# A bound of three on the scatters under way in a PEER block

### What is the reference?

```python
s_top, i_top = lax.top_k(scores, PEER_TOPK)              # 8 heads, 16 picks a head
best, pos = lax.top_k(cand, PEER_TOPK)
expert_idx = jnp.take_along_axis(cand_idx, pos, axis=-1)  # of 128 x 128 experts
gates = jax.nn.softmax(best, axis=-1).astype(h.dtype)
...
u = expert_u[i_blk]
vv = expert_v[i_blk]
act = jax.nn.gelu(jnp.einsum('td,tkd->tk', h_blk, u), approximate=False)
return jnp.einsum('tk,tkd->td', act * g_blk, vv)
```

### What does the change do?

Three semaphores in place of one per block take turns over the scatters in the order of issue. From the fourth scatter on, each waits for the landing of the scatter three places ahead. The wait at the start of a head is then needed only where the head before it is of the same block, and names the two other scatters that may still be under way. The wait ahead of the first load of gates counts the three semaphores. The dealing is as it was.

```diff
+IN_FLIGHT = 3
...
-        scattered = [sem(f"scattered{b}") for b in range(DENSE)]
+        scattered = [sem(f"scattered{i}") for i in range(IN_FLIGHT)]
...
                 b, h, k = CELLS[cell]
+                if cell >= IN_FLIGHT:
+                    pool.wait_ge(scattered[cell % IN_FLIGHT], 16 * (cell // IN_FLIGHT))
                 if k % HEAD_PICKS == 0:
                     pool.wait_ge(scat_ready, PH * b + h + 1)
-                    if h >= 1:
-                        pool.wait_ge(scattered[b], 16 * HEAD_PICKS * h)
+                    if h >= 1 and CELLS[cell - 1][0] == b:
+                        for i in range(1, IN_FLIGHT):
+                            pool.wait_ge(scattered[(cell - i) % IN_FLIGHT], 16 * ((cell - i) // IN_FLIGHT + 1))
                 nc.gpsimd.indirect_dma_start(out=gate_cells,
                                              out_offset=bass.IndirectOffsetOnAxis(ap=scat_idx[:, b, k:k + 1], axis=0),
-                                             in_=scat_gate[:, b, k:k + 1], in_offset=None).then_inc(scattered[b], 16)
+                                             in_=scat_gate[:, b, k:k + 1], in_offset=None).then_inc(scattered[cell % IN_FLIGHT], 16)
...
                 if u == 0:
-                    for b in range(DENSE):
-                        sc.wait_ge(scattered[b], 16 * NPICK)
+                    for i in range(IN_FLIGHT):
+                        sc.wait_ge(scattered[i], 16 * len(range(i, NPICK * DENSE, IN_FLIGHT)))
```

### Where does the old version spend its time?

One profiled execution on the slowest core, in us unless ns is written; L12 is line 12 of the kernel. 1 busy time (PEld: TensorE's weight loads), 2 busy tenths in 40 slices (PEclk: granted clock), 3 DMA queues, 4 the chain that ended last, 5 costly groups with the idle time before them and its releaser, 6 DMA issues.

```text
span 1790.4 us, 25762 instructions
## 1 busy us (share of the span) xinstructions
PE 1771.2 (99%) x9402; PEld 1504.8 (84%) x9402; DVE 1257.2 (70%) x2436; ACT 746.1 (42%) x1257; POOL 1037.1 (58%) x771
## 2 busy tenths in 40 slices
PE   9999999999999999999999999999999999999998
PEld 6777768888888888888899999998788888888886
DVE  5434252111678999998877777772799989988886
ACT  5734463222243323233466666653433333333331
POOL 6432413435243367677877777766688877777310
PEclk9999999999999999999999999999999999999999
DMA  5765542325222334434344545445999999999971
GB/s 186 251 212 168 159 143 92 107 89 195 75 95 83 111 125 160 153 133 156 117 155 151 169 148 170 150 162 199 367 384 377 391 391 391 386 365 362 373 266 71
DMA packets 189967, 368.69 MB, mean 206 GB/s; under 512 B 27905, under 2 KB 109953, under 8 KB 189714
## 3 DMA queue, kind: packets, MB, share of 16 engines
q1 hardware_dynamic: 101216, 209.74, 33.8%
q10 hardware_dynamic: 53810, 89.90, 14.1%
q0 software_dynamic: 34816, 67.41, 10.3%
HBM read 305.96 MB, written 61.01 MB: 205 GB/s over the span
## 4 chain that ended last, share of the span: by engine, by line
PE 87%; POOL 6%; DMA 2%; issue 2%; ACT 2%; DVE 1%; ACTq 0%; DVEq 0%; POOLq 0%
PE bank L563 24%; PE bank L567 24%; PE bank L566 24%; PE bank L930 12%; POOL gate_scratch L521 6%; DMA gate_scratch<-scat_gate,scat_idx 1%; DMA x<-in_x 1%; PE bank L846 1%; PE bank L699 1%; PE bank L726 1%; PE bank L712 1%; PE bank L770 0%; PE bank L779 0%; PE bank L606 0%; DMA gates<-gate_scratch 0%
## 5 line engine op out<-in xcount | busy, mean ns | idle before, releaser
L521 POOL DMA_INDIRECT gate_scratch<-scat_gate,scat_idx x384 | 451.8, 1177 | 163.6 <-issue 81.6
L471 POOL TENSOR_TENSOR w_lo<-stage,w_hi 128x1024 fp32r<-128x1024 f32 (+1 forms) x105 | 247.9, 2381 | 375.8 <-ACT w_hi L1013 341.5
L1013 ACT ACTIVATE w_hi<-stage 128x1024 fp32r<-128x1024 f32 (+1 forms) x284 | 292.4, 1042 | 194.0 <-PE bank L567 172.4
L563 PE MATMUL bank<-x_hi,w_lo 128*128 128x512 f32 (+1 forms) x864 | 336.3, 389 | 1.0 <-issue 0.6
L567 PE MATMUL bank<-x_hi,w_hi 128*128 128x512 f32 (+1 forms) x864 | 334.5, 387 | 0.0
L566 PE MATMUL bank<-x_lo,w_hi 128*128 128x512 f32 (+1 forms) x864 | 334.4, 387 | 0.0
L563 PE MATMUL bank<-w_hi,wt_lo 128*128 128x512 f32 x768 | 298.8, 389 | 2.3 <-DVE wt_lo L1869 2.3
L567 PE MATMUL bank<-w_hi,wt_hi 128*128 128x512 f32 x768 | 298.8, 389 | 0.0
L566 PE MATMUL bank<-w_lo,wt_hi 128*128 128x512 f32 x768 | 298.8, 389 | 0.0
L1617 DVE TENSOR_TENSOR w_lo<-stage,w_hi 128x1024 fp32r<-128x1024 f32 x178 | 216.7, 1221 | 67.5 <-ACT w_hi L1013 67.0
L508 POOL DMA_INDIRECT gat<-in_expert_v,eidx x128 | 147.5, 1153 | 101.2 <-DVE bank L1601 71.1
(11 more groups left out here) (287 smaller groups left out, 3131.5 us busy)
## 6 DMA issues: line engine op xcount, KB each, us to landing
stage<-in_expert_uT SPq DMA_DIRECT2D x128, 512.0 KB, 3.7
stage<-in_expert_v SPq DMA_DIRECT2D x128, 512.0 KB, 7.3
stage<-in_mix_stream SPq DMA_DIRECT2D x84, 512.0 KB, 3.6
gate_scratch<-zeros SPq DMA_DIRECT2D x32, 768.0 KB, 7.3
act<-activation_scratch ACTq DMA_DIRECT2D x32, 768.0 KB, 11.8
gates<-gate_scratch ACTq DMA_DIRECT2D x32, 768.0 KB, 19.4
activation_scratch<-act_out_a ACTq DMA_DIRECT2D x64, 256.0 KB, 2.0
activation_scratch<-act_out_b ACTq DMA_DIRECT2D x64, 256.0 KB
```

Of the source, the lines that this page charges most:

```text
L471: nc.gpsimd.tensor_tensor(w_lo[:, slot, 0:width], stage[:, slot % STAGE, 0:width], w_hi[:, slot, 0:width], ALU.subtract).then_inc(split_do ...
L521: nc.gpsimd.indirect_dma_start(out=gate_cells, out_offset=bass.IndirectOffsetOnAxis(ap=scat_idx[:, b, k:k + 1], axis=0), in_=scat_gate[:, ...
L563: ins = mm(dst, l_lo, r_hi, start=first, stop=False)
L1013: act_f(w_hi[:, slot, 0:width], stage[:, slot % STAGE, 0:width], ACT.Copy).then_inc(hi_done, 1)
```

### How fast was the old version?

| what | value |
|---|---|
| time, median of 3 runs | 1790.59 us (1790.4 to 1791.08) |
| the profiled execution: time, span | 1792.14 us, 1790.4 us |
| busy: PE (TensorE), DVE (VectorE), ACT (ScalarE), POOL (GpSimd) | 1771.2, 1257.2, 746.1, 1037.1 us |
| chain that ended last, by engine | PE 87%, POOL 6%, DMA 2%, issue 2% |
| the 384 scatters on POOL | 451.8 us busy, first at 631.3, last at 1250.0 us |
| their idle time before, by releaser | issue 81.6, PE L930 40.3, landing of scatters 26.8, PE L567 11.9 us |
| granted clock of TensorE | 1.0 |

### Faster or slower?

The edit cost 3.7% of the run time.

The kernel after takes 1856.6 us (median of 8 runs, 1853.4 to 1864.08), the kernel before 1791.98 us in the same comparison: ratio 1.0367, 95% interval 1.035 to 1.0384. The change costs some 65 us.

What follows compares the result with a forecast made beforehand. The prediction took GpSimd's scatters, up to the last landing, to set the value stage's start; 0.15 us on 216 paired scatters adds 32 us, less some 4 us of slack, +28 us, giving 1818 us, range 1793 to 1865.

Steps and rivals of the forecast that it cites:

- GpSimd's scatters set the start of the value stage, and TensorE cannot win back a late start: End of paired stage: last landing releases the gates' first load; TensorE idles only 2.3 us, so 1 us later costs about 1.
- The new wait bites when a landing is slow, beside the large loads: Scatters: three places are 4.3 us, so the wait is mostly met, except when a landing beside large loads is slow.
- The estimate of 0.8 us from a landing to the scatter that waited for it: GpSimd's bounded scatters: some 0.8 us more was estimated between a landing and the start of the next scatter.
- 0.15 us a scatter: Paired stage: added wait per scatter, taken below the computed +0.24 us because the 6.43 us landing came from the busiest stretch.
- the prediction's own formula: Paired scatters: max(4.3, landing + 0.8) over four landings gave a mean of 5.0 instead of 4.3, or +0.24 us a scatter.
- 32 us were counted: Paired stage: 0.15 us on each of 216 paired scatters was to add 32 us, before subtracting slack.
- Some 4 us of slack in the paired stage to subtract: GpSimd in the paired stage has hardly any slack; some 4 us taken off the 32 us, leaving +28 us.
- The early scatters are dealt loosely and absorb theirs: Scatters before the paired ones: dealt more loosely, they should absorb their added waits, so nothing was counted for them.
- The strongest way to the other side, landings that stay under 3.5 us: With three under way, waits are always met before GpSimd is ready; time stays 1791 us; within 0.2% given 0.17.

### Why was the prediction right in direction and too small?

The main cause of the outcome: a scatter may now start only when the one three places ahead has landed, and beside the 512 KB loads of expert weights a landing often takes longer than three issues of GpSimd (3.8 to 4.6 us). GpSimd therefore waits 70.5 us more between its 384 scatters (234.1 us idle in place of 163.6), the last one starts 61.75 us later, and TensorE stands idle for 67.3 us in place of 2.3 before the value stage, because the gates' first load waits for the last landing. With eight allowed under way in place of three the kernel took 1789.59 us, and with the loads cut to 8 KB but the bound of three kept 1795.26 us, against 1856.6 us as changed.

The forecast was 1818 us, 27 us more than before; the kernel took 65 us more. The chain of causes was right. Two terms of the sum failed: the added wait of a scatter was set at 0.15 us, where 0.27 us was measured, and the waits of the early scatters were set at nothing. Point by point:

- *GpSimd's scatters set the start of the value stage, and TensorE cannot win back a late start.* Right: TensorE's added wait of 65.0 us is the growth of the span (65.6 us) to within 1 us.
- *The new wait bites when a landing is slow, beside the large loads.* Right: the slow landings on the chain took 3.85 to 7.99 us while loads ran, and all took 2.12 to 2.13 us once they had stopped. With light loads the bound added 16.1 us between the first scatter and the last, with full ones 64.2 us. The estimate of 0.8 us from a landing to the scatter that waited for it was right, too (0.74 us).
- *0.15 us a scatter.* This is the main term that was mis-sized. Four landings of the kernel before gave +0.24 us as the mean of the larger of 4.3 us and the landing plus 0.8 us; the prediction cut that to 0.15 because the slowest of the four, 6.43 us, came from the busiest stretch. (A fifth landing on that chain, 3.49 us at 1146.81 us, would have made the mean +0.20.) Measured from 900 to 1200 us, inside the paired stage (in which TensorE forms the activations of expert tiles in pairs), it is +0.27 us (1.75 against 1.49 us a scatter). A slow landing was no exception there: at least 80 of 170 took more than 3.5 us, up to 7.16 us. With these 170 landings the prediction's own formula gives +0.20 us; the 0.07 us that is left is not explained. On all 216 scatters of the paired products 32 us were counted. They took 48.5 us longer (376.8 us from the first to the one after the last, in place of 328.3), or 0.22 us each, as the last of them ran after the loads had stopped.
- *Some 4 us of slack in the paired stage to subtract.* No run shows it by itself. The measured added time is what is left after any slack.
- *The early scatters are dealt loosely and absorb theirs.* Wrong, and the second term that failed: up to 900 us the kernel after has sent 144 scatters, the one before 151, and from the first scatter to the first one of the paired products it takes 16.4 us longer (290.9 in place of 274.5 us). With the bound left off the first 160 scatters the kernel took 1846.73 us, 9.9 us less than with it. That it is less than 16.4 us fits the traces, in which a scatter that is sent later meets less traffic, but was not tested.
- *The strongest way to the other side, landings that stay under 3.5 us.* They do so once the loads have stopped, in the last 67 us before the value stage (2.1 us); beside the loads about half do.

In the two traces the 155 early scatters add 16.4 us, the 216 of the paired products 48.5 us, and the last 13 take 0.7 us less: 64.2 us from the first scatter to the last, where the forecast had 28. The mechanism held; the sizes of two terms did not. The measured time lies inside the stated range, 1793 to 1865 us, only because the range was wide: the sum was 38.6 us short.

What stays open is how a load delays a scatter. The Trainium skill, "DMA: Bandwidth & Descriptors", section "Queues, rings and completion order", says that each DMA engine serves its queues in turn, a packet at a time; slow landings beside loads fit that, but no run here shows the order of packets inside an engine.

### What carries over to other kernels?

A bound on transfers under way is a rate: with N allowed, N of them take at least one landing and the restart behind it. The landing to put in is that beside the traffic of that stage, not the one without other traffic (2.12 us here, up to 7.99 beside loads), and with its spread, not its mean. Here the mean landing of 3.57 us and 0.74 us of restart are 4.3 us, no more than three scatters took before (4.5 us), so by the mean the bound costs nothing; the slow half of the landings made the loss. When a wait takes the larger of two times, the slow cases carry the cost, so a slow sample in a handful is no reason to trim the mean. An issuing engine that has no slack in the next stage cannot absorb delays of an earlier one: 7 scatters behind at 900 us became part of the end.

### What did the runs show of the hardware that had not been expected?

The granted clock of TensorE, 1.00 as long as it worked, fell to half, the 1.2 GHz level, while it stood idle, and was still there when it resumed. Windows of TensorE after (stretch, length, busy and matmuls, clock, DMA share, GB/s):

```profile
1256.00:1322.00 66.00, 0.16 (x1) 0.54 0.13 41
1322.00:1326.00 4.00, 2.49 (x6) 0.50 1.03 378
1326.00:1330.00 4.00, 4.00 (x11) 0.55 1.04 414
1330.00:1340.00 10.00, 10.00 (x46) 1.00 1.04 388
```

From 1326 to 1330 us 11 matmuls ran where 46 ran in the 10 us after, or 18 in 4 us. Seven fewer at 0.22 us each are some 1.5 us that the low clock cost there, little beside the 65.
